# A hybrid decoder layer on eight cores: opening convolutions at later jobs, a third place for tails, a later norm, one exponential of the running sums, and the heads' work ahead of the chunk's

## The edit

- The convolutions of the opening's tiles stand at other, later jobs (`OPEN_CONV` now names a job for each of three pieces).
- The third tail of the opening has a place of its own, over the start of `h0T`, and a semaphore of its own, so its copy waits for no earlier store.
- A chunk's norm on VectorE stands one job later, or at the same job behind the chunk's other steps (`NORM_N`), and the output's store with it.
- `exp(acum)` was taken by ScalarE for each chunk from a broadcast over 128 partitions ([128, 8, 128], f32). It is now taken once, on 32 partitions, stored as bf16 in DRAM (`eo_dram`), and broadcast from there into `Eo` for each chunk (`sp_eo`); the broadcast of the raw sums stays for `seg`.
- In part 4, from job `HEAD0`, `pe_pairs`, `act_pairs` and `dve_pairs` come ahead of the chunk's work of that job instead of behind it.

Declarations of the new buffers and semaphores are left out.

```diff
...
-OPEN_CONV = {("P", 0, "B"): 21, ("P", 0, 1): 21, ("M", 0, "B"): 22, ("M", 0, 1): 24}
+OPEN_CONV = {("M", 0, "B"): (24, 24, 24), ("P", 0, "B"): (25, 26, 27), ("P", 0, 1): (25, 26, 27), ("M", 0, 1): (28, 29, 30), ("M", 0, "C"): (31, 32, 33)}
 CONV_AT = [{} for _ in range(6)]
...
             for _ti in range(3):
-                _n = OPEN_CONV.get(_key, 3 * _i + 4) + _ti
+                _n = OPEN_CONV[_key][_ti] if _key in OPEN_CONV else 3 * _i + 4 + _ti
                 _q, _n = (_p, _n) if _n < len(JOBS[_p]) else (_p + 1, _n - len(JOBS[_p]))
...
 STATES_N = LAST_SSQ_N + 2
+NORM_N = [{n + 1 - any(n <= x < n + 1 and k != c for x, k in SSQ_N[p].items()): c for n, c in RSTD_N[p].items()} for p in range(5)]
...
         h0T = A.alloc([128, 16, 16], F32)
+        tail_open = h0T.rearrange("p h s -> p (h s)")[:, 0:67]
         tmp16 = A.alloc([128, 16], F32)
...
                         pe_dt_turns(e, w, n)
+                    if p == 4 and n >= HEAD0:
+                        pe_pairs(e, w, n)
                     pe_first(e, w, p - 1, n)
...
                     if p == 4 and n >= HEAD0:
-                        pe_pairs(e, w, n)
                         if 0 <= n - DEC_N < 80:
...
                 e.copy(out=samples_of(u)[:, :, 3:7], in_=by_seq(b[:, 300:364]))
-                if m >= 2:
-                    w.wait_ge(TL_OUT[m % 2], "tail", m - 2)
-                i = e.copy(out=tailst[m % 2], in_=b[:, 297:364])
+                i = e.copy(out=tail_open if m == 2 else tailst[m], in_=b[:, 297:364])
             i.then_inc(*AC.ev("evt", *key, ti))
...
                     e.copy(out=samples_of(u)[:, :, 3:7], in_=by_seq(ps_all[:, 2, 300:364]))
-                    if m >= 2:
-                        w.wait_ge(TL_OUT[m % 2], "tail", m - 2)
+                    w.wait_ge(TL_OUT[m % 2], "tail", 0 if m == 4 else m - 2)
                     i = e.copy(out=tailst[m % 2], in_=ps_all[:, 2, 297:364])
...
                         w.wait_ge(DV, "seg", 3, 4)
-                        w.wait_ge(AC, "eo", 3, 4)
                     if t >= 2:
...
             e.activation(out=eac, in_=acum[:, c0:c0 + 64], func=AF.Exp).then_inc(*AC.ev("eac"))
+            e.activation(out=eab, in_=acum[:, NPRE:NPRE + SQ0], func=AF.Exp).then_inc(*AC.ev("eab"))
...
                 w.wait_ge(PE, "y", *prev)
-            if c < 8:
-                w.wait_ge(RB_IN[chunk_no(g, c) % 2], "rb", g, c)
-                e.activation(out=Eo[s], in_=Rbs[rb_place(g, c)], func=AF.Exp).then_inc(*AC.ev("eo", g, c))
             w.wait_ge(DV, "seg", g, c)
...
                         continue
+                    if p == 4 and n >= HEAD0:
+                        act_pairs(e, w, n)
                     if n in RSTD_N[p]:
...
                     if p == 4 and n >= HEAD0:
-                        act_pairs(e, w, n)
                         if n - DEC_N == 81:
...
                 w.wait_ge(EA_OUT, "ea")
+                w.wait_ge(EO_OUT, "eo")
             wt = tokP[0:q, c, 8 * g:8 * g + 8].unsqueeze(2).to_broadcast([q, 8, 64])
...
             if c < 8:
-                w.wait_ge(AC, "eo", g, c)
+                w.wait_ge(EO_IN[chunk_no(g, c) % 2], "eo", g, c)
                 e.tensor_tensor(out=Eo[s], in0=Eo[s], in1=Cs[g % 2][:, c0:c0 + 128].unsqueeze(1).to_broadcast([128, 8, 128]), op=MUL).then_inc(*DV.ev("csc", g, c))
...
                         dve_dt_turns(e, w, n)
+                    if p == 4 and n >= HEAD0:
+                        dve_pairs(e, w, n)
+                    if n in NORM_N[p] and n not in RSTD_N[p]:
+                        dve_chunk_norm(e, w, *NORM_N[p][n])
                     dve_first(e, w, p - 1, n)
...
                         dve_chunk_pre(e, w, p - 1, PRE_N[p].index(n))
-                    if n in RSTD_N[p]:
-                        dve_chunk_norm(e, w, *RSTD_N[p][n])
                     if n in SEG_N[p]:
                         dve_seg(e, w, p - 1, SEG_N[p].index(n))
+                    if n in NORM_N[p] and n in RSTD_N[p]:
+                        dve_chunk_norm(e, w, *NORM_N[p][n])
                     if p == 4 and n >= HEAD0:
-                        dve_pairs(e, w, n)
                         if 0 <= n - DEC_N < 80:
...
                 w.wait_ge(PE, "cv", "M", *DIAGS[s - 4])
+                if s == 4:
+                    w.wait_ge(PE, "cv", "P", *DIAGS[0])
             for k in range(4):
...
             w.wait_ge(AC, "ev", *key, 1)
-            e.dma_start(out=o_tail[t if g == 4 else 16 + ssd_channel(g, t)], in_=tailst[m % 2]).then_inc(*TL_OUT[m % 2].ev("tail", m))
+            o = o_tail[t if g == 4 else 16 + ssd_channel(g, t)]
+            if m == 2:
+                e.dma_start(out=o, in_=tail_open).then_inc(*TL_OPEN.ev("tail", m))
+            else:
+                e.dma_start(out=o, in_=tailst[m % 2]).then_inc(*TL_OUT[m % 2].ev("tail", m))
         def sp_dt(e, w):
+            w.wait_ge(TL_OPEN, "tail", 2)
             w.wait_ge(DV, "sd")
...
             e.dma_start(out=ea_dram, in_=eac).then_inc(*EA_OUT.ev("ea"))
+            w.wait_ge(AC, "eab")
+            e.dma_start(out=eo_dram, in_=eab).then_inc(*EO_OUT.ev("eo"))
             w.wait_ge(DC_OUT, "dc")
...
                 w.wait_ge(EA_OUT, "ea")
+                w.wait_ge(EO_OUT, "eo")
                 w.wait_ge(DV, "toks")
...
                 w.wait_ge(DV, "seg", *before)
-                if before[1] < 8:
-                    w.wait_ge(AC, "eo", *before)
             e.dma_start(out=Rbs[rb_place(g, c)][0:q, :, 0:q], in_=ac_dram[8 * g:8 * g + 8, c0:c0 + q].partition_broadcast(q)).then_inc(*RB_IN[chunk_no(g, c) % 2].ev("rb", g, c))
+
+        def sp_eo(e, w, g, c):
+            before = two_before(g, c)
+            if before:
+                w.wait_ge(PE, "y", *before)
+            e.dma_start(out=Eo[chunk_no(g, c) % 2], in_=eo_dram[8 * g:8 * g + 8, 128 * c:128 * c + 128].partition_broadcast(128)).then_inc(*EO_IN[chunk_no(g, c) % 2].ev("eo", g, c))
...
                         sp_rb(e, w, p - 1, 1)
+                        sp_eo(e, w, p - 1, 0)
+                        sp_eo(e, w, p - 1, 1)
+                    if n in POST_N[p][0:6]:
+                        sp_eo(e, w, p - 1, POST_N[p].index(n) + 2)
                     if n == POST_N[p][7]:
                         sp_state_out(e, w, p - 1)
-                    if n in RSTD_N[p]:
-                        sp_u(e, w, *RSTD_N[p][n])
+                    if n in NORM_N[p]:
+                        sp_u(e, w, *NORM_N[p][n])
                     for c in range(2, 9):
...
                             sp_rb(e, w, p - 1, c)
...
```

More of the change, by code:

```diff
@@ L269, in build @@
     ea_dram = dscr("ea_dram", [32, 64])
+    eo_dram = dscr("eo_dram", [32, 1024], BF16)
     with ExitStack() as st:
@@ L293, in build @@
         RB_IN = sem_ring("rb_loaded", 2)
+        EO_OUT, EO_IN = sem("exp_acum_stored", 16), sem_ring("exp_acum_loaded", 2)
         SB_IN = sem_ring("state_loaded", 3)
@@ L299, in build @@
         TL_OUT = sem_ring("tail_stored", 2)
+        TL_OPEN = sem("tail_of_opening_stored", 16)
         PH_OUT = sem("p_ssd_stored", 16)
@@ L515, in build @@
         eac = A.alloc([32, 64], F32)
+        eab = A.alloc([32, 1024], BF16)
         A.off = XB
```

## The computation

```python
proj = h @ w_in                     # 2048 -> gate, x_lru, z, x/B/C, dt
xl, lru_buf_new = causal_conv(x_lru, conv_lru_w, conv_lru_b, lru_buf)
hl, lru_h_new = rglru(xl, ...)      # gates: sigmoid of two products per head; then a scan over tokens
xbc, ssd_buf_new = causal_conv(xbc_raw, conv_ssd_w, conv_ssd_b, ssd_buf)   # the "tail" goes out as the new buffer
xbc = silu(xbc)
# SSD, by chunks of 128 tokens, 4 groups of 8 heads
acum = cumsum(dtc * A, axis=2)
lmat = exp(where(causal, acum[i] - acum[j], -inf)) * dt
y_diag = einsum('bcijgr,bcjgrp->bcigrp', cb * lmat, xr)
y_off = einsum('bcign,bcgrpn->bcigrp', Cc, h_starts) * exp(acum)
yg = (y + d_skip * xs) * silu(z)
yg = yg * rsqrt(mean(yg * yg) + EPS)         # per group of 512
mix = concat([lru_out, ssd_out * g]) @ w_out
```

## Baseline

| what (slowest core of the profiled execution) | us |
|---|---|
| profiled execution: its time / its span | 2497.13 / 2495.6 |
| TensorE (PE) busy | 2341.6 (94%) |
| VectorE (DVE) / ScalarE (ACT) busy | 1138.4 / 902.9 |
| 125 to 175 us: PE busy, granted clock | 34.50 of 50, 0.73 |
| 175 to 235 us: PE busy, granted clock | 59.11 of 60, 0.81 |
| 700 to 860 us: PE busy, ACT busy, clock | 129.12 and 95.53 of 160, 0.93 |
| 960 to 1265 us: PE, DVE, ACT busy, DMA share | 283.31, 216.70, 190.26 of 305, 0.77 |
| ScalarE, 300 to 1100 us: L1169 (exponential of the broadcast sums) | 30.2, 29 records of 1043 ns |
| PE waiting for convolution evacuations, 125 to 235 us: for L1089, for L1075 | 8.0, 7.0 |

### One profiled run, no edit

The page is one execution under the profiler, slowest core; times in us unless marked ns, Lnnn a source line. Parts: engine busy times, 40 slices in busy tenths (PEclk is TensorE's granted clock), DMA queues, the critical chain, the costliest instruction groups (busy, mean ns, idle before and its releaser), DMA issues.

```text
span 2495.6 us, 42883 instructions; the slowest of 8 cores (2460.2 to 2495.6 us)
## 1 busy us (share of the span) xinstructions
PE 2341.6 (94%) x17168; PEld 1446.9 (58%) x17168; DVE 1138.4 (46%) x1920; ACT 902.9 (36%) x1451; POOL 267.6 (11%) x502
## 2 busy tenths in 40 slices
PE   6979999999998779999999999999999999999996
PEld 3545556555564445555566566666666666666664
DVE  4621574637645657777751274223213311331258
ACT  4443464646546676556653232100110011001133
POOL 1010210201110121111100000000000000000102
PEclk8778999999999899999999999999999999999998
DMA  8222424433242266797656564444444444444533
GB/s 220 97 36 49 87 54 92 81 62 77 61 93 48 45 128 144 183 204 184 170 103 161 117 148 81 69 76 68 73 71 70 75 68 75 70 71 74 87 58 144
DMA packets 163187, 241.60 MB, mean 97 GB/s; under 512 B 34064, under 2 KB 110608, under 8 KB 162992
## 3 DMA queue, kind: packets, MB, share of 16 engines
q0 software_dynamic: 38448, 131.71, 32.3%
q1 hardware_dynamic: 123392, 105.67, 14.5%
q10 hardware_dynamic: 1152, 1.48, 0.2%
HBM read 333.47 MB, written 37.05 MB: 148 GB/s over the span
## 4 chain that ended last, share of the span: by engine, by line
PE 82%; ACT 6%; DVE 6%; issue 3%; DMA 1%; DVEq 0%; ACTq 0%; POOL 0%; SPq 0%; POOLq 0%
PE ps L705 29%; PE ps L2011 19%; PE ps L2029 17%; PE ps L1998 5%; PE ps L669 2%; PE ps L730 2%; PE ps L652 1%; PE ps L759 1%; DVE arena L1579 1%; PE ps L791 1%; ACT arena L1244 1%; DMA arena<-w_in 1%; PE ps L919 1%; PE ps L2039 1%; ACT L1089 1%
## 5 line engine op out<-in xcount | busy, mean ns | idle before, releaser
L705 PE MATMUL ps<-arena 128*128 128x364 bf16 (+5 forms) x5760 | 956.6, 323 | 3.7 <-ACT arena L1064 2.3
L705 PEld LDWEIGHTS ps<-arena 128*128 128x128 bf16 (+1 forms) x5760 | 556.1, 99 | 345.0 <-issue 31.0
L2011 PE MATMUL ps<-arena 128*128 128x364 bf16 (+1 forms) x3072 | 475.6, 317 | 0.0
L2029 PE MATMUL ps<-arena 128*128 128x364 bf16 x2816 | 435.8, 317 | 0.0
L2011 PEld LDWEIGHTS ps<-arena 128*128 128x128 bf16 x3072 | 300.2, 98 | 174.9 <-issue 0.6
L2029 PEld LDWEIGHTS ps<-arena 128*128 128x128 bf16 x2816 | 274.7, 98 | 160.5
L2077 ACT ACTIVATE arena<-ps 128x728 f32<-128x728 f32 (+1 forms) x128 | 72.8, 621 | 753.0 <-PE ps L2011 753.0
L2137 DVE TENSOR_TENSOR arena<-arena 128x1088 bf16<-128x1088 f32 x64 | 82.7, 1292 | 379.0 <-ACT arena L2077 379.0
L2153 DVE TENSOR_TENSOR arena<-ps,arena 128x728 f32<-128x728 f32 x112 | 79.8, 748 | 249.3 <-PE ps L2029 249.3
L1681 POOL DMA_DIRECT2D arena<-w_in x72 | 39.9, 555 | 841.5 <-PE ps L705 505.0
L1998 PE MATMUL ps<-arena 128*128 128x364 bf16 (+1 forms) x768 | 120.4, 320 | 3.5 <-ACT arena L1209 3.5
(11 more groups left out here) (235 smaller groups left out, 2314.2 us busy)
## 6 DMA issues: line engine op xcount, KB each, us to landing
arena<-w_in POOLq DMA_DIRECT2D x72, 512.0 KB, 6.0
arena<-w_up POOLq DMA_DIRECT2D x64, 512.0 KB, 5.5
arena<-w_down POOLq DMA_DIRECT2D x64, 512.0 KB, 5.6
arena<-ac_dram SPq DMA_DIRECT2D x32, 512.0 KB, 6.5
s_ssd<-arena SPq DMA_DIRECT2D x16, 1024.0 KB, 6.6
arena<-w_out POOLq DMA_DIRECT2D x32, 512.0 KB, 6.8
arena<-xm SPq DMA_DIRECT2D x12, 728.0 KB, 9.9
arena<-xr SPq DMA_DIRECT2D x16, 544.0 KB, 4.9
```

The lines of the kernel that those rows point to most:

```text
L705: i = e.matmul(out, lhsT=wt[:, kc, :], rhs=xn[:, kc, c0:c0 + n], start=kc == 0, stop=kc == 15)
L2011: m = e.matmul(bks[:, ti, 0:nt], lhsT=sl[:, kc, :], rhs=hpT[:, kc, t0:t0 + nt], start=kc == 0, stop=kc == 15)
L2029: m = e.matmul(bks[:, ti, 0:nt], lhsT=sl[:, jc, :], rhs=hbuf[:, jc, t0:t0 + nt], start=jc == 0, stop=jc == 15)
```

## Expected

TensorE, busy 2341.6 of 2495.6 us, was taken to bound the kernel, so only its idle time behind ScalarE up to about 1265 us could return: 12 + 5 + 7 = 24 us, 2474 - 24 = 2450 us, range 2434 to 2471 us.

## Measured

Run time went down by 1.7%.

The changed kernel takes 2432.47 us (median of 4 runs) beside 2474.17 us for the kernel before. The ratio is 0.9832, 95% interval 0.981 to 0.9854. That is 41.7 us less where 24 were forecast, and 1.5 us under the range of 2434 to 2471 us.

A forecast was written before the change was run, and what follows sets the result against it.

The forecast's parts named there:

- all three terms of the sum: Savings forecast behind the opening, in the chunk stages and in the heads: 12 + 5 + 7 = 24 us.
- The third tail place takes the 7 us away whole: Opening: ScalarE's last tail copy waits for a store, idling TensorE 6.95 us; the new place removes that wait.
- the other 8: Opening, 125 to 235 us: rest of 15.0 us of convolution waits, mostly removed by projection jobs ahead; 12 us taken, 3 left.
- Later norm and 32 exponentials off ScalarE: Chunk stages, 235 to 700 us: later norm and 32 exponentials of 1.04 us off ScalarE shorten TensorE's waits, 5 us.
- the two wait rows: Chunk stages, 235 to 700 us: TensorE waits 13.0 us for evacuations and 6.3 us for the L892 product behind VectorE's norm.
- A quarter of the 48.6 us: Heads, 700 to 1265 us: gates and convolutions wait 19.9, 19.6 and 9.1 us for ScalarE; 12 us comes back.
- 5 for VectorE's work behind long scans and more DMA: Heads: 5 us lost to VectorE's decode and chunk steps, now behind long scans, and more DMA, leaving 7 us gained.
- The way to the other side: Heads: late decode states or scans stall nine chunks' products 5 us each, losing 45 us; time about 2490 us.

## Review

### Why the prediction was right in its direction and too small in its size

The forecast was 2450 us (2434 to 2471), the measured time 2432.5 us. It was said that TensorE bounds the kernel and that the change can only return time in which it stands idle behind ScalarE, before about 1265 us. The place was right: the stages behind the heads are unchanged (1157 us before and after on cores whose clock was not reduced there). That only idle time counts was wrong (the clock's cost fell too, by up to 14.0 us in all), and all three terms of the sum were too small: 12, 5 and 7 us were forecast for the stretch behind the opening (up to part 1), the chunk stages (from there to the first gate product) and the heads (from there to the first product of their norm), and these became 17.4, 15.5 and 12.6 us shorter. These are means over the undisturbed cores, those whose clock was not reduced in the opening; "on the fastest cores" below takes the shortest time of each piece of the chunk stages.

**The main cause is the opening's convolutions at later jobs; it is the largest of the single pieces.** With these jobs and the third tail's old place put back the kernel took 2451.97 us, 19.5 us more than the changed kernel's 2432.47, and the stretch from the opening's last matmul to part 1 was 85.5 us again instead of 66.9. With the tail's old place alone put back it was 69.6 us, so 15.9 of the 18.6 us are the jobs' alone.

- *The third tail place takes the 7 us away whole, later convolutions most of the other 8: 12 us.* The sum was a third too small (17.4 us shorter on undisturbed cores) and the credit was wrongly given. With the tail's old place alone put back the stretch grew only by 2.7 us and the kernel took 2427.0 us, no more than the changed kernel's 2432.5. ScalarE still waited 6.75 us for the store, but 2.86 us of that reached TensorE, because the later convolutions leave dt jobs in front. I added two cures of one wait as if each had its own. What the place gives with the convolutions at their old jobs no run shows.
- What I left out of the opening. First, the granted clock: idle and clock together make the gain. In this stretch the clock's cost fell from 7.1 to 2.2 us, and idle time from 17.6 to 4.5 us. On core 5, 117 to 185 us, the kernel before shows:

```profile
117.00:185.00 68.00, 53.77 (x458) 31.51 (x458) 11.48 (x36) 29.24 (x49) 7.73 (x18) 0.92 0.21 34
```

and the kernel after (columns: stretch, its length, busy time of TensorE, its weight loads, VectorE, ScalarE and GpSimd, granted clock, DMA share, GB/s):

```profile
117.00:185.00 68.00, 64.44 (x582) 38.66 (x581) 15.29 (x42) 33.07 (x72) 8.56 (x20) 0.97 0.34 55
```

TensorE's 14.23 us of gaps became 3.56 us, and the granted clock rose from 0.92 to 0.97 of the full 2.4 GHz. Before, it stood at 0.50 (1.2 GHz) from 124.5 to 131.3 us and from 138.2 to 141.6 us, at and behind gaps of 4.55 and 3.38 us; after, only from 178.4 to 181.8 us, behind one of 3.56 us. The Trainium skill, "TensorE: Matmul & The Clock Gate" (What's actually happening), calls the throttled state the default, which activity releases; by that rule fewer gaps mean a higher clock, and this stretch agrees. The term was missing in the other stages too: the clock's cost fell by 5.1 us in the chunk stages and by 4.0 us in the heads. Second, ScalarE's table loads. Before, the dt evacuations (exponential) alternated with the convolutions' (silu), and from 117 to 147 us core 5 has these:

```profile
126.82 1.28 ACT L1089 ACT_TABLE_LOAD   x1 [1.59 <-PE ps L730]
132.26 1.28 ACT L1073 ACT_TABLE_LOAD   x1 [2.72 <-PE ps L705]
134.44 1.28 ACT L1089 ACT_TABLE_LOAD   x1
141.97 1.28 ACT L1075 ACT_TABLE_LOAD   x1 [3.64 <-PE ps L705]
143.84 1.28 ACT L1089 ACT_TABLE_LOAD   x1
```

Later convolutions put all dt evacuations first, and one load is left before 147 us. The Trainium skill, "ScalarE: Activation LUTs" (What ACT_TABLE_LOAD costs), gives about 1283 ns for a load; the rows agree at 1.28 us. How much of TensorE's waiting the loads made, beside the order of the evacuations itself, no run separates.

- *Later norm and 32 exponentials off ScalarE: 5 us in the chunk stages.* These stages became 15.5 us shorter in the mean of undisturbed cores, 13.5 on the fastest. This was the step furthest off. With the exponential of each chunk back on ScalarE they were 8.6 us longer on the fastest cores, near 2.9 us for each of the three chunk groups, where each holds eight exponentials of 1.04 us: about a third of ScalarE's saving reached TensorE. I had priced it by part of the two wait rows (19.3 us in all); idle on undisturbed cores, counting every gap, was 27.9 us, and fell to 18.2. The norm does stand ahead of the chunk's product, as I had said, but not by the releaser that the row names (L1341, VectorE's copy of a projection, for which the product does not wait). In the kernel before, core 5:

```profile
329.42 1.14 DVE L1495 SCALAR_TENSOR_TENSOR arena<-arena 128x128 bf16<-128x128 bf16 x4
330.47 0.51 DVE L1341 CAST arena<-ps 128x346 bf16<-128x346 f32 x1
...
330.65 0.27 ACT L1177 COPY arena<-ps 128x128 f32<-128x128 f32 x1 [2.87 <-DVE arena L1495]
...
331.16 0.25 PE L892 MATMUL ps<-arena 128*64 128x128 bf16 x2 [1.98 <-DVE arena L1341]
```

The norm (L1495) releases ScalarE's copy of the squares' sums (L1177), and that the product. My mistake was that the later place takes the norm out of this chain. It does not: the norm stands there in the changed kernel too, where the wait is 1.04 us, and it stayed at 1.02 to 1.12 us with the norm's old place put back, but was 1.97 us and more with the exponentials put back. So the norm's place gives 1.8 us in these stages, and the exponential is what shortened this wait.

- *A quarter of the 48.6 us that the heads' products and convolutions wait for ScalarE comes back, 12 us, less 5 for VectorE's work behind long scans and more DMA: 7 us.* The heads became 12.6 us shorter. On the core of my rows the three waits fell by 15.9 us, not 12, and the other waits together grew by 1.8 us (from 16.4 to 18.2, with one of 5.2 at the chunk's product), not 5; on undisturbed cores idle fell by 10.8 us in all and the clock's cost by 4.0. So the 12 was too small, the 5 too large, the clock was left out, and the norm was given no part. With the norm's old place alone put back the heads were 7.5 us longer, with the order alone 6.1, with the exponential alone 2.3, with norm and exponential together 9.8. The three alone add to 15.9, more than the 12.6: as far as the spread of the cores allows (553.2 to 560.2 us with the order put back), each is worth less without the others.
- *The way to the other side, late states and products of nine chunks stalled by 5 us each, at a DMA share of 0.77.* The share from 960 to 1265 us is 0.76 after the change, with more traffic in earlier stages. The sums' broadcasts land later (10.0 against 6.5 us), and one chunk's product waits 5.2 us, not nine; that did not turn the gain.

In the chunk stages the pieces put back singly (exponential, norm, heads' order) explain 8.6 + 1.8 + 1.0 = 11.4 of the 13.5 us on the fastest cores. The three chunk groups are accounted for: they took 450.1 us before and 440.1 after, and 449.8 with norm and exponential both put back. What is left is in the last piece, from the fourth group's start to the first gate product: 73.9 us before and 70.4 after, of which the norm gives 0.8, the order 1.0 and the exponential nothing. The rest of it, and the lower clock cost of the stage (6.3 to 1.2 us in the mean), belong to no single piece; what sets them stays open.

### What to carry to other kernels

Before pricing a wait, ask what work stands ahead of the waiting engine: two changes that cure one wait are worth it once, and here, with the convolutions moved behind ready dt jobs, a buffer's extra place was worth 2.7 us of the 18.6. Work taken off a helper engine that bounds nothing by its busy share (ScalarE 36%) can still return a third of its time when it stands in every round's chain, so price it by the rounds and not by a part of the longest wait rows. A releaser that a wait row names is to be checked against what the code waits for: here it was off by one instruction that ended 0.07 us later. And look at which function tables alternate: moving one kind of evacuation behind another took away four loads of 1.28 us in a 30 us stretch in which TensorE waited for ScalarE.

### What the runs showed that I had not expected

- The clock is part of the gain. On undisturbed cores, in the stretch after the opening, it made up to 4.9 of the 17.4 us, in the chunk stages 5.1 of 15.5, in the heads 4.0 of 12.6. With the convolutions' old jobs and the tail's old place put back its cost in the first of these was 7.0 us again.
- Two neighbouring cores can run the opening at a lower granted clock while the other six do not: with the exponential put back, cores 6 and 7 took 130.5 and 131.2 us for the opening against 115.2 to 118.9 us for the others, and 2448.4 and 2448.7 us in all against 2427.3 to 2432.0. The slowest core sets the metric, so such a pair adds about 20 us to a run; the pages of one core can't tell it from the kernel, the list of cores can. Core 1 of the kernel before, from which I read my rows, was one of such a pair.
- The added broadcasts are 32 of 256 KB. Their queue moved 33328 more packets and 8.46 MB more, some 254 bytes each, and its packets took ((17.7% x 2431.6) - (14.5% x 2495.6)) = 69 us more of all 16 DMA engines. Only 37 us of that, 1.2 us for each broadcast, are the packets under 300 bytes, summed from the trace of core 1; the rest is that the queue's other packets took longer, those of about 512 bytes 148 instead of 121 us. The time fell all the same.
